# Recurrent, attention and feed-forward blocks in fp32 on TensorE: the joints between blocks reordered

**Profiler page.** One profiled execution on the slowest core, in us unless ns is written; L12 is line 12 of the kernel. 1 busy time (PEld: TensorE's weight loads), 2 busy tenths in 40 slices (PEclk: granted clock), 3 DMA queues, 4 the chain that ended last, 5 costly groups with the idle time before them and its releaser, 6 DMA issues.

```text
span 2613.7 us, 53863 instructions
## 1 busy us (share of the span) xinstructions
PE 2464.0 (94%) x20175; PEld 2392.4 (92%) x20175; DVE 1613.4 (62%) x2637; ACT 1105.0 (42%) x1515; POOL 249.9 (10%) x387
## 2 busy tenths in 40 slices
PE   5999979999999999998788999969999999999997
PEld 5999979999999999998787767969999999999996
DVE  5888567664566556654864546476664666456654
ACT  4378443443344334443542424344433344334433
POOL 1010130000000000002232300220000000000012
PEclk8999989999999999999899989989999999999999
DMA  6554634555565555655444612525555555555551
GB/s 215 161 170 155 192 120 153 182 176 183 171 188 183 179 179 172 188 183 155 118 119 138 216 49 76 182 89 185 179 183 178 176 185 179 182 173 181 185 182 56
DMA packets 428646, 425.61 MB, mean 163 GB/s; under 512 B 29116, under 2 KB 416276, under 8 KB 428264
## 3 DMA queue, kind: packets, MB, share of 16 engines
q1 hardware_dynamic: 422872, 413.53, 51.0%
q0 software_dynamic: 5248, 8.16, 1.0%
q10 hardware_dynamic: 432, 2.66, 0.3%
HBM read 420.86 MB, written 3.95 MB: 163 GB/s over the span
## 4 chain that ended last, share of the span: by engine, by line
PE 84%; DVE 10%; ACT 3%; issue 2%; SPq 0%; DMA 0%; POOL 0%; DVEq 0%; ACTq 0%; POOLq 0%
PE acc L1623 26%; PE acc L1624 26%; PE acc L1625 26%; DVE lo L1078 2%; DVE f L1313 2%; DVE ssum L1090 1%; PE acc L1863 1%; ACT hi L741 1%; DVE xnl L1107 1%; PE mis L1959 1%; PE mis L1881 1%; PE mis L1958 1%; PE mis L1910 1%; SPq L537 0%; PE mis L1764 0%
## 5 line engine op out<-in xcount | busy, mean ns | idle before, releaser
L1078 DVE TENSOR_TENSOR lo<-raw,hi 128x1024 fp32r<-128x1024 f32 x752 | 907.6, 1223 | 822.7 <-ACT hi L741 822.1
L741 ACT ACTIVATE hi<-raw 128x1024 fp32r<-128x1024 f32 x752 | 785.2, 1055 | 886.2 <-PE acc L1625 884.0
L1623 PE MATMUL acc<-xnh,hi 128*128 128x264 f32 x3664 | 1055.1, 288 | 60.9 <-issue 29.8
L1625 PE MATMUL acc<-xnh,lo 128*128 128x264 f32 x3664 | 1050.9, 287 | 0.0
L1624 PE MATMUL acc<-xnl,hi 128*128 128x264 f32 x3664 | 1049.5, 286 | 0.0
L1623 PEld LDWEIGHTS acc<-xnh,hi 128*128 128x128 f32 x3664 | 701.5, 191 | 66.7 <-issue 43.0
L1624 PEld LDWEIGHTS acc<-xnl,hi 128*128 128x128 f32 x3664 | 701.5, 191 | 0.5
L1625 PEld LDWEIGHTS acc<-xnh,lo 128*128 128x128 f32 x3664 | 697.3, 190 | 0.0
L1625 PE MATMUL acc<-hh,lo 128*128 128x264 f32 x2112 | 601.1, 285 | 0.0
L1623 PE MATMUL acc<-hh,hi 128*128 128x264 f32 x2112 | 601.0, 285 | 0.0
L1624 PE MATMUL acc<-hl,hi 128*128 128x264 f32 x2112 | 600.0, 284 | 0.0
(11 more groups left out here) (299 smaller groups left out, 1811.2 us busy)
## 6 DMA issues: line engine op xcount, KB each, us to landing
raw<-in_w_ffn_g SPq DMA_DIRECT2D x192, 512.0 KB, 4.5
raw<-in_w_ffn_u SPq DMA_DIRECT2D x192, 512.0 KB, 3.8
raw<-in_w_ffn_d SPq DMA_DIRECT2D x192, 512.0 KB, 3.7
raw<-in_w_rg_in SPq DMA_DIRECT2D x64, 512.0 KB, 5.2
raw<-in_w_rg_o SPq DMA_DIRECT2D x32, 512.0 KB, 4.3
raw<-in_w_mla_o SPq DMA_DIRECT2D x32, 512.0 KB, 3.6
cpage_h<-in_cache_kv_latent SPq DMA_DIRECT2D x48, 256.0 KB, 4.5
raw<-in_w_dkv SPq DMA_DIRECT2D x8, 512.0 KB, 4.4
```

Of the source, the lines that this page charges most:

```text
L741: act.activation(hi[:, c % SPLIT, :, 0:n], raw[:, c % RAW, :, 0:n], ACT.Copy).then_inc(s.hi_ready, 1)
L1078: dve.tensor_tensor(lo[:, c % SPLIT, :, 0:n], raw[:, c % RAW, :, 0:n], hi[:, c % SPLIT, :, 0:n].bitcast(F32), ALU.subtract).then_inc(s.lo_ ...
L1623: pe.matmul(out, wh, xh, start=start, stop=False)
L1625: return pe.matmul(out, wl, xh, start=False, stop=stop)
```

**Starting point.**

| what | value |
|---|---|
| time, median of 3 runs | 2615.02 us (2608.7 to 2619.79) |
| the profiled execution's own time | 2615.39 us |
| its span | 2613.7 us |
| TensorE matmul busy | 2464.0 us, 94% |
| VectorE busy | 1613.4 us, 62% |
| ScalarE busy | 1105.0 us, 42% |
| GpSimd busy | 249.9 us, 10% |
| mean granted TensorE clock | 0.974 of full speed |

**Reference program.**

```python
def trunk(x, ...):
    for l in range(DEPTH):                       # 2 layers
        g = P['norm_g'][l]
        xn = rms_norm(x, g[0])
        if l < N_A:   out = recurrent_block(xn, ...)            # ends in @ w_o
        else:         out = mla(xn @ w_dq, ...) @ P['w_mla_o']  # latent attention
        x = x + rms_norm(out, g[1])                             # joint 0, joint 2
        f = conv_ffn(rms_norm(x, g[2]), ...)     # (gelu(conv(xn @ w_g)) * (xn @ w_u)) @ w_d
        x = x + rms_norm(f, g[3])                               # joint 1, end
        if l == N_A - 1:
            c, kr = shared_kv(x, ...)            # rms_norm(x, kv_in_g) @ w_dkv
    return x, ...
```

**Change tried.**

`last_group` computes the last group of a block one output tile after the other, and each tile is evacuated as it ends (`block_end`); the first tile's part of the squares goes into the sum over partitions ahead of the second's (`block_sum` on TensorE). On VectorE `block_sum` multiplies `f` by `rf` two tiles at a time and adds to `x` in the operation that applies the norm's weight; GpSimd adds no more. `first_pair` computes the first two groups of the next block together, tile by tile of the operand, into four banks; the order in which their chunks are loaded changes to match. The squares of the new `x` are summed by pairwise additions (`rows_add`, `row_sums`) in place of one reduction over 16 tiles. At the latent joint `xnh` and `xnl` are split from `x` itself, and the norms' weights are applied to the weight chunks (`split_by_rows`), so that the query projection uses the same operand. Behind the last block, two transposed output pieces are copied out after the root and not before it. Cut to its core:

```diff
-XN_0, XN_1, XN_KV, XN_Q, XN_3 = (KT * n for n in range(5))
+XN_0, XN_1, XN_KV, XN_3 = (KT * n for n in range(4))
 PAR_STEPS = 19
+RAMP_SPLITS = [()] * 3 + [(3,)] + [()] * 3 + [(4, 5)] + [()] * 3 + [(6, 7)] + [()] * 3 + [(8,), (9, 10, 11)]
...
+        DQ_BANKS = ((acc[1], mis[2]), (acc[2], acc[3]))
...
-                for j in range(0, KT, 2 if b == 3 else 1):
-                    pool.wait_ge(s.fnorm, 16 * b + j + 1)
-                    pool.tensor_tensor(x[:, j, :], x[:, j, :], f[:, j, :], ALU.add).then_inc(s.x_tile, 1)
...
+            def split_by_rows(c, base):
+
+                act.wait_ge(s.raw_loaded[c % RAW], loaded(c))
+                act.wait_ge(s.chunk_used, c - SPLIT + 1)
+                n = split_width(c)
+                for k in range(4):
+                    last = act.activation(hi[:, c % SPLIT, k, 0:n], raw[:, c % RAW, k, 0:n], ACT.Copy,
+                                          scale=PT[:, base + k:base + k + 1])
+                last.then_inc(s.hi_ready, 1)
...
+            def block_end(b, n_f, acc_done, split_c):
+
+                act.wait_ge(s.acc_read, acc_done - 1)
+                act.activation(sq_last[:, 0, :], f[:, KT - 2, :], ACT.Square).then_inc(s.sq_half, 1)
+                if split_c:
+                    for e in range(3):
+                        split_c(e)
+                act.wait_ge(s.acc_read, acc_done)
+                act.activation(sq_last[:, 1, :], f[:, KT - 1, :], ACT.Square).then_inc(s.sq_done, 1)
+
+            def block_ramp(n, base, xt, split_c):
+
+                for j in range(KT):
+                    act.wait_ge(s.x_tile, xt + j + 1)
+                    if base is None:
+                        ins = act.activation(xnh[:, j, :], x[:, j, :], ACT.Copy)
+                    else:
+                        ins = act.activation(xnh[:, j, :], x[:, j, :], ACT.Copy, scale=PT[:, base + j:base + j + 1])
+                    ins.then_inc(s.xn_hi, 1)
+                    act.activation(f[:, j, :], x[:, j, :], ACT.Square)\
+                        .then_inc(s.sq_done if j == KT - 1 else s.sq_tile, 1)
+                    for e in RAMP_SPLITS[j]:
+                        split_c(e)
+                for e in RAMP_SPLITS[KT]:
+                    split_c(e)
...
-            block_norm(0, N_RGO, 2 * G_FFN0)
-            ramp(N_X1, PT_NORM + 2 * KT, 16, f, C_FFN0)
+            block_end(0, N_RGO, 2 * G_FFN0, lambda e: split(C_FFN0 + e))
+            root(N_RGO, D)
+            block_ramp(N_X1, PT_NORM + 2 * KT, 16, lambda e: split(C_FFN0 + e))
             root(N_X1, D)
             ffn(0, C_FFN0, H_FFN0)
-            block_norm(1, N_F0, 2 * G_DKV)
-            ramp(N_X2, PT_KVIN, 32, f, C_DKV)
-            scaled(hh, PT_NORM + 4 * KT, 32)
+            block_end(1, N_F0, 2 * G_DKV, lambda e: split_by_rows(C_DKV + e, latent_base(C_DKV + e)))
+            root(N_F0, D)
+            block_ramp(N_X2, None, 32, lambda e: split_by_rows(C_DKV + e, latent_base(C_DKV + e)))
             root(N_X2, D)
...
-            block_norm(3, N_F1, 2 * G_END, range(len(mid), len(mid) + 2))
-            for n in range(len(mid) + 2, len(plan)):
+            block_end(3, N_F1, 2 * G_END, None)
+            root(N_F1, D)
+            for n in range(len(mid), len(plan)):
                 rows_out(n)
...
+            row_adds = [0]
+
+            def rows_add(to, other):
+                row_adds[0] += 1
+                dve.tensor_tensor(to, to, other, ALU.add).then_inc(s.row_step, 1)
+                dve.wait_ge(s.row_step, row_adds[0])
+
             def row_sums(sq_from):
 
-                dve.tensor_reduce(ssum[:, :], sq_from.rearrange("p j t -> p t j"), AX.X, ALU.add)\
-                    .then_inc(s.sum_ready, 1)
+                n = sq_from.shape[1] // 2
+                while n > 1:
+                    rows_add(sq_from[:, 0:n, :], sq_from[:, n:2 * n, :])
+                    n //= 2
+                dve.tensor_tensor(ssum[:, :], sq_from[:, 0, :], sq_from[:, 1, :], ALU.add).then_inc(s.sum_ready, 1)
...
-            def last_add(j):
-
-                dve.wait_ge(s.fnorm, 16 * 3 + j + 1)
-                dve.tensor_tensor(x[:, j, :], x[:, j, :], f[:, j, :], ALU.add).then_inc(s.x_odd, 1)
-
-            def block_norm(b, base, n_f, ready):
-
-                done = 2 * b
+                        column(i, a)
+                column(3, 0)
+
+            def block_end(b, n_f, c_last, take, split_c):
+
+                dve.wait_ge(s.half_done, b + 1)
+                evac(take(0))
                 dve.wait_ge(s.sq_step, SQ_STEPS * (b + 1))
                 dve.tensor_tensor(ssum[:, :], sq_sum[:, 0, :], sq_sum[:, 1, :], ALU.add).then_inc(s.sum_step, 1)
-                dve.wait_ge(s.sum_step, done + 1)
-                dve.wait_ge(s.sq_done, n_f + 1)
-                dve.tensor_tensor(ssum[:, :], ssum[:, :], sq_last[:, 0, :], ALU.add).then_inc(s.sum_step, 1)
-                dve.wait_ge(s.sum_step, done + 2)
-                dve.tensor_tensor(ssum[:, :], ssum[:, :], sq_last[:, 1, :], ALU.add).then_inc(s.sum_ready, 1)
+                dve.wait_ge(s.sum_step, b + 1)
+                dve.wait_ge(s.sq_half, b + 1)
+                dve.tensor_tensor(ssum[:, :], ssum[:, :], sq_last[:, 0, :], ALU.add).then_inc(s.sum_ready, 1)
+                if split_c:
+                    split_c(0)
+                    split_c(1)
+                dve.wait_ge(s.chunk_used, c_last + 1)
+                evac(take(1))
+                if split_c:
+                    split_c(2)
                 inverse(n_f, rf)
-                for j in range(KT):
-                    dve.scalar_tensor_tensor(out=f[:, j, :], in0=f[:, j, :], scalar=PT[:, base + j:base + j + 1],
-                                             in1=rf[:, :], op0=ALU.mult, op1=ALU.mult).then_inc(s.fnorm, 1)
-                    if ready and j >= 3:
-                        ready(j - 3)
-                    if b == 3 and j % 2 == 0 and j:
-                        last_add(j - 1)
-                if b == 3:
-                    last_add(KT - 1)
-                if ready:
-                    for j in range(KT - 3, KT):
-                        ready(j)
+
+            def block_sum(b, base, each):
+
+                dve.wait_ge(s.acc_read, 2 * (G_FFN0, G_DKV, G_FFN1, G_END)[b])
+
+                def scale(p):
+                    dve.tensor_tensor(f[:, 2 * p:2 * p + 2, :], f[:, 2 * p:2 * p + 2, :],
+                                      rf[:, :].rearrange("p (a t) -> p a t", a=1).to_broadcast([P, 2, T]), ALU.mult)\
+                        .then_inc(s.fnorm, 1)
+
+                scale(0)
+                for p in range(KT // 2):
+                    if p == 1:
+                        scale(1)
+                    dve.wait_ge(s.fnorm, 8 * b + p + 1)
+                    for j in range(2 * p, 2 * p + 2):
+                        dve.scalar_tensor_tensor(out=x[:, j, :], in0=f[:, j, :], scalar=PT[:, base + j:base + j + 1],
+                                                 in1=x[:, j, :], op0=ALU.mult, op1=ALU.add).then_inc(s.x_tile, 1)
+                    if 1 <= p < KT // 2 - 1:
+                        scale(p + 1)
+                    for j in range(2 * p, 2 * p + 2):
+                        each(j)
+
+            def block_ramp(b, n, base_f, base, xn0, split_c):
+
+                def each(j):
+                    dve.wait_ge(s.xn_hi, xn0 + j + 1)
+                    if base is None:
+                        ins = dve.tensor_tensor(xnl[:, j, :], x[:, j, :], xnh[:, j, :].bitcast(F32), ALU.subtract)
+                    else:
+                        ins = dve.scalar_tensor_tensor(
+                            out=xnl[:, j, :], in0=x[:, j, :], scalar=PT[:, base + j:base + j + 1],
+                            in1=xnh[:, j, :].bitcast(F32), op0=ALU.mult, op1=ALU.subtract)
+                    ins.then_inc(s.xn_ready, 1)
+                    for e in RAMP_SPLITS[j]:
+                        split_c(e)
+                    if j in (7, 11):
+                        dve.wait_ge(s.sq_tile, (KT - 1) * b + j + 1)
+                        rows_add(f[:, 0:4, :], f[:, j - 3:j + 1, :])
+
+                block_sum(b, base_f, each)
+                dve.wait_ge(s.sq_done, n + 1)
+                rows_add(f[:, 0:4, :], f[:, 12:16, :])
+                row_sums(f[:, 0:4, :])
+                for e in RAMP_SPLITS[KT]:
+                    split_c(e)
+                inverse(n, rx)
...
+                if sec == 0:
+                    dve.wait_ge(s.chunk_used, c0 + 8)
+                    gate_out(0, mis[0:2])
+                    up_out()
+                    split(c0 + 12)
+                    split(c0 + 13)
+                    conv(0)
+                    split(c0 + 14)
+                    split(c0 + 15)
+                    product(0)
+                    pair(1, lead=False)
+                with dve.Fori(2 if sec == 0 else 0, 8) as i:
...
+            def last_copy(g):
+                return lambda m: dve.tensor_copy(f_tile(KT - 2 + m), acc[2 * (g % 2) + m][:, 0:T])
+
```

(197 more changed lines are left out.)

138 lines of the change are left out of this document (73 added, 65 removed).

**Estimate beforehand.** TensorE was taken to bound the kernel at its full matmul rate, except at joints, where it waits for VectorE. Three joints at 15 us plus 3 at the end gave 48 us: 2615 - 48 = 2567 us, range 2553 to 2590.

**Effect.** Faster: a run takes 1.4% less time than it did.

| | before | after |
|---|---|---|
| time, median of 3 runs | 2615.02 us | 2576.74 us (2576.69 to 2582.46) |
| ratio after to before, 95% interval | | 0.9863 (0.9823 to 0.9902) |
| the profiled execution's own time | 2615.39 us | 2582.46 us |
| its span | 2613.7 us | 2580.8 us |
| TensorE matmul busy | 2464.0 us, 94% | 2468.3 us, 96% |

The medians are 38.3 us apart, the two profiled executions 32.9 us. The 5.4 us between the two figures lie in executions that left no trace; what follows accounts for the 32.9 us.

A forecast was written before the change was run, and what follows sets the result against it.

The forecast's parts named there:

- TensorE's pause is 6.5 us: At joint 0, TensorE starts on one finished operand tile and pauses 6.5 us, from about 361 to 367.5.
- The pair takes 27.5 us, and the clock's recovery 4 to 5 us: At the joint, first two groups take 27.5 us for 16 tiles, losing 4.5 us; clock recovery adds 4 to 5 us.
- No second pause follows, so 15 us are gained: At each joint, the third group finds free banks; the joint loses 16 us instead of 31, gaining 15 us.
- the late factor `rx`: Before the change, joint 0's third group waited after 407 for `rx`, held back by the 8.23 us sum of squares.
- The pairwise sum takes about 2 us instead of 8.23: At the joint, VectorE's pairwise sum of squares takes about 2 us instead of 8.23.
- The latent joint: The joint that drops 16 VectorE passes but pays dearer splits; it was also to gain 15 us.
- The end gains 3 us: At the kernel's end, where VectorE alone works, about 3 us are gained.
- The way to a slower end, VectorE overloaded by the additions taken over from GpSimd: At joints, 2.6 us per tile pauses TensorE sixteen times; pair takes 42 us, total 2630; slower by over 0.5%: chance 0.03.

**Why the prediction was right on the total and wrong on where it comes from.**

The forecast was 2567 us (2553 to 2590), from 15 us at each of three joints and 3 us at the end, 48 us. Measured were 2576.74 us, 38 us less than before. The traces place 32.9 us: 9.1, 6.0 and 8.4 us at the joints, 7.2 at the end, 2.7 at the norm ahead of the first block and -0.5 elsewhere. That the total lay within the range is in part luck: the joints gave 21.5 us less than forecast, and the end and that first norm 6.9 us more. The median lies 5.7 us below the traced execution besides, which no trace explains.

**The main cause is the pairing of two groups.** While the operand's 16 tiles are being written, VectorE sets the pace, and TensorE has room for twelve matmuls per tile, not six. With the two groups put one after the other, their chunks loaded and split in that order, and all else kept, the kernel took 2604.05 us: 27 of the 38 us were gone, and the joints kept 2.4 of their 23.5 us, although the pause was still short and the sum still light. In the same 31 us of the first joint TensorE did 115 matmuls instead of 178. Without the pairing, the short pause and the light sum buy little; what the pairing would buy without them both was not run.

**"TensorE's pause is 6.5 us": right.** It was 7.0 us, where it had been 16.0 us. The Trainium skill's page "ScalarE: Activation LUTs", section "What ACT_TABLE_LOAD costs", puts a table load at about 1283 ns; the trace agrees with 1.28 us. In the kernel after this load stands on the chain ahead of the square root; before the change it was over 1.0 us before the root could start.

**"The pair takes 27.5 us, and the clock's recovery 4 to 5 us": right together.** From the pair's first matmul to the third group's first it was 32.6 us. VectorE had the last tile ready 27.7 us after the start, although before most stages of splits it sat idle about 0.75 us, because ScalarE rounds a chunk first. TensorE's last 48 matmuls began only at 390.3 and ran at half the clock until 394.4.

**"No second pause follows, so 15 us are gained": this step failed.** It held up to the third group, which began 39.6 us after TensorE's end instead of 51.7. As TensorE had then run at half its clock until 418.6 in the kernel before, the lead was 14.6 us at the fourth group. Then 5.5 us were given back: TensorE waited 0.4 us in the fourth group and 3.2 us ahead of the fifth, and ran 3.4 us at half its clock behind that. The reason is where the sum over partitions stood. The squares' sum was ready at 397.2, TensorE reached the sum only at 403.7 in the middle of the third group, VectorE stood idle 4.0 us and then owed splits. With that sum one chunk earlier the kernel took 2571.09 us, the wait for splits fell from 3.6 to 0.9 us, and the feed-forward joints gained 13.4 and 12.6 us in its trace, near the 15 us forecast; in total the medians are 5.7 us apart, with overlapping intervals. The forecast had also taken the late factor `rx` for the whole wait of the third group before the change; `rx` was ready at 405.9, the group began at 412.7, because VectorE owed it a split.

**"The pairwise sum takes about 2 us instead of 8.23": right, and needed.** Behind the last tile it took 2.5 us. With one reduction put back the kernel took 2595.39 us: 8.14 us of VectorE stood ahead of three splits, and TensorE waited 4.8 us for the second. In the trace that cost 2.6, 4.4 and 2.5 us at the joints. The forecast overlooked that the first norm uses the same sum: 2.7 us.

**The latent joint gained 6.0 us, not 15.** The kernel's trace shows pauses of 4.0, 1.8 and 2.7 us inside it, ahead of tiles and of a chunk that is split row by row. No run separated this, so that the dearer splits are its cause is argued only.

**"The end gains 3 us": 7.2 us, by something not foreseen.** With GpSimd adding every tile to `x` again (before the change, at the end, only every second), the three joints lost nothing, and the end lost 7.7 us. With nothing but one 0.10 us instruction on GpSimd added behind the last tile, the end lost 5.7 of its 7.2 us. So most of what `x` on VectorE alone pays comes from GpSimd finishing early, so that the program's end need not wait for the drain, of 10.4 to 11.7 us, that every trace shows behind GpSimd's last instruction. The 1.5 us left with the late instruction are what the forecast had put at 3.

**The way to a slower end, VectorE overloaded by the additions taken over from GpSimd, did not occur.** It needed 2.6 us of VectorE per tile; a pair of tiles cost 2.24 us (0.62 for the scaling, 0.81 and 0.81) against 2.6 us a pair before. The Trainium skill's page "SBUF — State Buffer", section "SBUF: two separate sides", says that a VectorE operation with two SBUF inputs and a GpSimd operation that reads SBUF lock each other out of a shared port pair. The trace agrees: the operation on `xnl` took 0.98 us with GpSimd adding beside it and 0.49 us alone. That slowdown cost the joints no time: the last 48 matmuls of the pair started at 390.2 with it and at 390.3 without it. Up to there VectorE had no idle time in the slower kernel, where otherwise it waited about 0.75 us for ScalarE ahead of three stages of splits: the longer operations filled those waits.

**Evacuating the last two output tiles one by one was a small part.** With both tiles of the last group ending together again, the chain to the factor grew by 0.6 us, and the kernel took 2585.17 us, 8.4 us more, of which the trace shows 5.2 at the joints and the end; the rest is not resolved by these runs.

**What to carry to other kernels.**

While an operand is being written at another engine's pace, let every finished tile feed more than one group, if accumulation banks are free (here two groups, four banks); without that, shortening the chain was worth 2.4 us in three joints here. Then look two or three groups further: a sum that the next factor needs must stand in TensorE's order where its input becomes ready, or the factor is late and the engine that waits for it owes its splits afterwards. And let GpSimd's last instruction come well ahead of the end, here 12 us or more.

**What the runs showed that was not expected.**

- Every trace has a drain of GpSimd behind its last instruction, of 10.4 to 11.7 us, and the program ends only after it. Before the change it ended at 2613.5, 4.8 us after SyncE had seen the last output out; after, it ended at 2563.1, where it was hidden. One 0.10 us memset at 2572.4 was enough to expose it.
- In the first joint, after a wait of 3.2 us ahead of the fifth group, the granted clock was at half for 3.4 us; at each joint's first pause it was at half for 6.8 us after the change and for 17.1 us before.
- VectorE's reduction of 16 tiles of 264 columns took 8.14 us for 4224 elements per partition; an addition over 1056 elements took about 1.2 us.
